# Gate and up projections by seven block products per unit in 18 of 22 units, the residual parked in HBM, and the activation's high and low part both made on VectorE

## Chip, cores and metric

The kernel runs on one core of one Trainium2 chip. The metric is the device time of one execution in microseconds (us), lower is better. Before the change three runs took 2184.09, 2180.16 and 2182.79 us: median 2182.79.

## What is computed

One inference step of a decoder trunk of two layers, model width 1024, over 512 prompt tokens and 32 sample tokens (8 sequences of 4), all in float32. The kernel treats them as one set of T = 544 tokens.

```
x = x + 0.5*swiglu(rmsnorm(x, n1), ffn1_gu, ffn1_down)        # swiglu(h): (silu(gate)*up) @ w_down
h = rmsnorm(x, n_mix)                                         # gate, up = split(h @ w_gu), each 2816 wide
x = x + concat(gated linear attention(h), window attention(h)) @ w_out
x = x + 0.5*swiglu(rmsnorm(x, n2), ffn2_gu, ffn2_down)        # final rmsnorm after the last layer
```

The outputs are the normed x of both token sets, the new attention states and the new key and value caches. There are four feed-forward halves (two in each layer), and in each of them the gate and up projections multiply a 544x1024 activation by a 1024x5632 weight. The change is about these.

## The kernel before

**Layout.** Features lie on the 128 partitions and tokens on the free axis. x is 8 tiles of 128x544 in SBUF. A float32 product is made of three TensorE products: each operand is split into a high part (rounded to fp32r) and a low part (the rest), and `product` (L374) issues w_hi by x_hi, w_lo by x_hi and w_hi by x_lo, each for two token halves of TH = 272 columns: 6 matmuls for a block of 128x128 weights.

**Weights** come as a stream of chunks of 128x1024 (8 blocks, 512 KB). SyncE loads a chunk into one of two buffers w_raw (L351). ScalarE copies it to w_hi (`high_part`, L740 to L745), one of four slots. GpSimd subtracts to w_lo (L366). TensorE waits for `lo_ready`, and a slot is written again when `chunk_done` says that TensorE has left it.

**A feed-forward half** (`ffn_half`, on each engine) has 44 gate and up chunks (22 units f, each one gate and one up chunk of 48 matmuls), then 8 output tiles of the down projection (three chunks each, 132 matmuls). For a unit VectorE scales the gate from PSUM by 1/rms (L1029), ScalarE takes its silu (L786), VectorE multiplies up and gate twice, once rounded into act_hi (L1034) and once in full into a_buf (L1036), and subtracts for act_lo (L1039). Each of the first three reads PSUM and one tile of SBUF; L1039 reads two tiles of SBUF. The down projection's output is scaled by 0.5 and 1/rms (L1046) and added to x (L1050), and `boundary` makes the next h_hi and h_lo (`new_h`, L989 and L992) and sums squares (L1003). `norm_sum` adds them over partitions on TensorE (L444), ScalarE takes the root (L762), and VectorE the reciprocal (L1008). The first product of a half starts once five of the eight tiles of h are made, and norm_sum comes behind it.

**The mixer** (both attention groups) lies between the halves. An order of steps written out by hand (`mixer_steps`) interleaves its 19 input projections, attention pieces and the output projection.

**What sets the order.** Every engine has one queue of instructions, worked off in order, and semaphores between the engines. SyncE's queue holds all the weight loads, ScalarE's the others.

Of the kernel before, what the change touches and what calls it, by code (L numbers as in the profile page):

```python
# [17 lines left out]
F32 = mybir.dt.float32  # L18
F32R = mybir.dt.float32r
# [5 lines left out]
P = 128  # L25
# [31 lines left out]
CH_ALL = DEPTH * CH_LAYER + RING  # L57
assert CH_LAYER % RING == 0 and CH_IN % RING == 0
# [94 lines left out]
def trunk(nc, xT, stream, gains, lparams, wa2, cos_t, sin_t, swa_mask, samp_mask, gla_mask,  # L153
# [14 lines left out]
    with ctx:  # L168

        x = sb("x", [P, KT, T])  # L170
        h_hi = sb("h_hi", [P, KT, T], F32R)
        h_lo = sb("h_lo", [P, KT, T], F32R)
        arena = plan["at"]
        act_hi = sb("act_hi", [P, FT, T], F32R)
        act_lo = sb("act_lo", [P, FT, T], F32R)

        w_raw = sb("w_raw", [P, RAW, KT * P])
        w_hi = sb("w_hi", [P, RING, KT * P], F32R)
        w_lo = sb("w_lo", [P, RING, KT * P], F32R)

# [3 lines left out]
        sq_buf = sb("sq_buf", [P, 2, T])  # L184
        ssum = sb("ssum", [P, T])
        s_ring = sb("s_ring", [P, 4, 2, P])
        ones = sb("ones", [P, P])
        ident = sb("ident", [P, P])
        lp = sb("lp", [P, 44])
# [8 lines left out]
        LG, BG, GG, SG, SK, SKS = 0, 24, 26, 30, 34, 42  # L198
# [63 lines left out]

        def s_tile(u):

            return (g_buf, sq_buf)[u % 2][:, :, :].rearrange("p a n -> p (a n)")[:, 0:1024]
# [32 lines left out]
        up_used = sem("up_used")  # L298
        act_ready = sem("act_ready")
        down_used = sem("down_used")  # L300
# [39 lines left out]
        N_LOADS = 9  # L340

# [3 lines left out]
        @block.sync  # L345
        def _(sp):
            with sp.Fori(0, CH_ALL // RING) as i:
                for q in range(RING):

                    sp.wait_ge(lo_ready, i * RING + (q + 1 - RAW + RING))  # L350
                    sp.dma_start(w_raw[:, q % RAW, :], stream[i * RING + q]).then_inc(raw_loaded[q % RAW], 16)  # L351
# [8 lines left out]
        def _(pool):  # L360
            pool.memset(ones[:, :], 1.0).then_inc(ones_set, 1)
            pool.sem_inc(lo_ready, RING)
            with pool.Fori(0, CH_ALL // RING) as i:
                for q in range(RING):
                    pool.wait_ge(hi_ready, i * RING + (q + 1))
                    pool.tensor_tensor(w_lo[:, q, :], w_raw[:, q % RAW, :], w_hi[:, q, :].bitcast(F32),  # L366
                                       ALU.subtract).then_inc(lo_ready, 1)


        @block.tensor  # L370
        def _(pe):
            pe.sem_inc(chunk_done, RING)
# [11 lines left out]
            def model_tile(dst, chunk, slot, hb=None):  # L384

                pe.wait_ge(lo_ready, chunk + (1 + RING))
                for k in range(KT):
                    if hb is not None and k >= 5:
                        pe.wait_ge(h_ready, hb + (k + 1))
                    ins = product(dst, slot, k * P, h_hi[:, k, :], h_lo[:, k, :], k == 0, k == KT - 1)  # L390
# [6 lines left out]

            def ffn_half(l, half):
                ch = l * CH_LAYER + half * (CH_FFN + CH_MIX)
                fb = l * (2 * FT) + half * FT  # L400
                hb = l * (3 * KT) + half * 2 * KT
                pe.wait_ge(h_ready, hb + 5)
                for q in range(4):
                    if q == 3:
                        pe.wait_ge(norm_root, l * 3 + (half * 2 + 1))
                    model_tile(pair(q), ch + q, q, hb if q == 0 else None).then_inc(chunk_done, 1)
                    if q == 0:
                        norm_sum(l * 3 + half * 2)
# [1064 lines left out]
```

## Time and profile before

| | us |
|---|---|
| runs (three) | 2184.09, 2180.16, 2182.79 |
| median | 2182.79 |
| profiled execution, first to last instruction (span) | 2178.1 |
| TensorE busy in the span | 2116.3 (97%) |
| VectorE, ScalarE, GpSimd busy | 811.9 (37%), 581.5 (27%), 800.7 (37%) |

The profile is of one execution; it has no time but the span, and the median of the runs is 4.7 us above that. A busy share is an average over all stages. A row of the list of groups gives line, engine, operation, output and inputs, shape, count, then busy time in us, mean time of one in ns, then idle time of the engine before it and who ended it. A matmul's duration of some 290 ns is its passage, not the distance to the next one, since matmuls overlap: the rate has to be read from a stretch of them.

### The profile page before, as it was taken

The page shows a single profiled execution, that of the slowest core. Times are in us where ns is not written, and L with a number is a line of the kernel's source. Part 1 is how long each engine was busy: PE and PEld are TensorE (multiplying, and loading weights), DVE is VectorE, ACT ScalarE, POOL GpSimd, SP SyncE. Part 2 cuts the span into 40 slices and gives each one's busy share as a digit, 9 for nine tenths or more (in the row PEclk, how much of TensorE's full clock was granted, in tenths as well). Part 3 has the DMA queues.
Part 4 walks back from the last instruction along what each step waited for, and adds up shares of the span by engine and source line. Part 5 has one row for each costly group of instructions (what it writes and reads, how often), then busy time and mean ns, then how long its engine had stood idle before and what let it go on. Part 6 is the DMA issues. An engine that isn't in the chain of part 4 may idle for free.

```text
span 2178.1 us, 40378 instructions
## 1 busy us (share of the span) xinstructions
PE 2116.3 (97%) x16718; PEld 2078.8 (95%) x16718; DVE 811.9 (37%) x1125; ACT 581.5 (27%) x795; POOL 800.7 (37%) x337
## 2 busy tenths in 40 slices
PE   6999999999999999999999999999999999999996
PEld 6999999998889999999999999999898999999996
DVE  5222222486257222222332222226754452222224
ACT  3222222235233222222232222222532322222222
POOL 3333344432113333344433333444221233444443
PEclk9999999999889999999999999999997999999998
DMA  4222222421212222222222222233221122222222
GB/s 137 90 87 87 87 87 97 132 78 50 81 51 78 87 88 88 88 93 97 89 87 87 87 88 88 96 96 123 69 90 39 61 88 87 87 87 87 92 92 99
DMA packets 56869, 190.53 MB, mean 87 GB/s; under 512 B 8976, under 2 KB 10672, under 8 KB 56240
## 3 DMA queue, kind: packets, MB, share of 16 engines
q1 hardware_dynamic: 48960, 176.31, 25.0%
q10 hardware_dynamic: 7824, 13.00, 1.8%
q8 instruction: 63, 1.03, 0.2%
q14 instruction: 22, 0.18, 0.0%
HBM read 184.37 MB, written 6.95 MB: 88 GB/s over the span
## 4 chain that ended last, share of the span: by engine, by line
PE 92%; DVE 6%; issue 1%; ACT 0%; DMA 0%; DVEq 0%; ACTq 0%
PE ps L379 84%; DVE h_hi L989 2%; PE ps L538 1%; DVE ssum L1003 1%; PE ps L651 1%; PE ps L527 1%; DVE h_lo L992 1%; PE ps L444 1%; PE ps L645 1%; PE ps L690 1%; PE ps L718 0%; PE ps L510 0%; DVE x L1323 0%; PE ps L679 0%; PE ps L704 0%
## 5 line engine op out<-in xcount | busy, mean ns | idle before, releaser
L366 POOL TENSOR_TENSOR w_lo<-w_raw,w_hi 128x1024 fp32r<-128x1024 f32 x332 | 800.3, 2411 | 1359.4 <-ACT w_hi L745 1345.2
L379 PE MATMUL ps<-h_hi,w_hi 128*128 128x272 f32 x3424 | 718.8, 291 | 23.8 <-DVE h_lo L992 22.1
L379 PE MATMUL ps<-h_lo,w_hi 128*128 128x272 f32 x3424 | 712.9, 290 | 0.0
L379 PE MATMUL ps<-h_hi,w_lo 128*128 128x272 f32 x3424 | 710.8, 289 | 0.0
L745 ACT ACTIVATE w_hi<-w_raw 128x1024 fp32r<-128x1024 f32 x328 | 347.5, 1060 | 1349.2 <-PE ps L379 1349.1
L379 PEld LDWEIGHTS ps<-h_hi,w_hi 128*128 128x128 f32 x3424 | 544.1, 190 | 28.8 <-issue 24.8
L379 PEld LDWEIGHTS ps<-h_hi,w_lo 128*128 128x128 f32 x3424 | 543.4, 190 | 0.0
L379 PEld LDWEIGHTS ps<-h_lo,w_hi 128*128 128x128 f32 x3424 | 538.9, 190 | 0.0
L379 PE MATMUL ps<-act_lo,w_hi 128*128 128x272 f32 x1408 | 291.6, 289 | 0.0
L379 PE MATMUL ps<-act_hi,w_hi 128*128 128x272 f32 x1408 | 291.2, 288 | 0.0
L379 PE MATMUL ps<-act_hi,w_lo 128*128 128x272 f32 x1408 | 290.4, 288 | 0.0
L1034 DVE TENSOR_TENSOR act_hi<-ps,g_buf 128x544 f32 x88 | 63.8, 725 | 605.3 <-ACT g_buf L786 605.3
L379 PEld LDWEIGHTS ps<-act_hi,w_hi 128*128 128x128 f32 x1408 | 221.5, 188 | 0.0
L379 PEld LDWEIGHTS ps<-act_hi,w_lo 128*128 128x128 f32 x1408 | 221.4, 189 | 0.0
L379 PEld LDWEIGHTS ps<-act_lo,w_hi 128*128 128x128 f32 x1408 | 219.8, 189 | 0.0
L1046 DVE SCALAR_TENSOR_TENSOR a_buf<-ps,rs 128x544 f32<-128x544 f32 x32 | 23.2, 725 | 363.9 <-PE ps L379 363.9
L1029 DVE TENSOR_TENSOR g_buf<-ps,rs 128x544 f32<-128x544 f32 x88 | 63.8, 725 | 154.9 <-PE ps L379 154.3
L989 DVE TENSOR_SCALAR h_hi<-x,lp 128x544 fp32r<-128x544 f32 x48 | 97.8, 2039 | 1.9
L1039 DVE TENSOR_TENSOR act_lo<-a_buf,act_hi 128x544 f32 x88 | 76.3, 867 | 10.8
L1036 DVE TENSOR_TENSOR a_buf<-ps,g_buf 128x544 f32<-128x544 f32 x88 | 62.9, 715 | 0.0
L786 ACT ACTIVATE g_buf<-g_buf 128x544 f32<-128x544 f32 x88 | 56.5, 643 | 0.0
L992 DVE SCALAR_TENSOR_TENSOR h_lo<-x,lp,h_hi 128x544 fp32r<-128x544 f32 x48 | 41.7, 869 | 1.7
(213 smaller groups left out, 1246.8 us busy)
## 6 DMA issues: line engine op xcount, KB each, us to landing
w_raw<-stream SPq DMA_DIRECT2D x332, 512.0 KB, 3.4
x<-xT ACTq DMA_DIRECT2D x8, 272.0 KB, 6.3
y_d<-x SPq DMA_DIRECT2D x8, 272.0 KB, 2.1
s<-s_d ACTq DMA_DIRECT2D x2, 1024.0 KB, 4.9
s_s_d<-s ACTq DMA_DIRECT2D x2, 1024.0 KB, 4.6
kc<-kc_d ACTq DMA_DIRECT2D x2, 512.0 KB, 5.2
vc<-vc_d ACTq DMA_DIRECT2D x2, 512.0 KB, 6.6
k_s_d<-kc_d ACTq DMA_DIRECT2D x2, 496.0 KB, 8.9
```

The costliest lines, as they stand in the source:

```text
L366: pool.tensor_tensor(w_lo[:, q, :], w_raw[:, q % RAW, :], w_hi[:, q, :].bitcast(F32), ALU.subtract).then_inc(lo_ready, 1)
L379: ins = pe.matmul(dst[:, hf, :], w[:, slot, cols], r[:, hf * TH:(hf + 1) * TH], start=first and w is w_hi and r is rhs_hi, stop=last and r ...
L444: ins = pe.matmul(dst[:, hf, :], ones[:, :], squares[:, hf * TH:(hf + 1) * TH], start=True, stop=True)
L745: act.activation(w_hi[:, q % RING, :], w_raw[:, q % RAW, :], ACT.Copy).then_inc(hi_ready, 1)
L786: act.activation(g_buf[:, q, :], g_buf[:, q, :], ACT.Silu).then_inc(silu_done, 1)
L989: dve.tensor_scalar(h_hi[:, n, :], x[:, n, :], gain, None, ALU.mult).then_inc(h_step, 1)
L992: dve.scalar_tensor_tensor(out=h_lo[:, n, :], in0=x[:, n, :], scalar=gain, in1=h_hi[:, n, :].bitcast(F32), op0=ALU.mult, op1=ALU.subtract) ...
L1029: dve.tensor_tensor(halves(g_buf[:, q, :]), pair(2 * q), halves(rs[:, :]), ALU.mult).then_inc(gate_scaled, 1)
L1034: dve.tensor_tensor(halves(act_hi[:, i * 2 + q, :]), pair(2 * q + 1), halves(g_buf[:, q, :]), ALU.mult)
L1036: dve.tensor_tensor(halves(a_buf[:, q, :]), pair(2 * q + 1), halves(g_buf[:, q, :]), ALU.mult).then_inc(up_used, 1)
L1039: dve.tensor_tensor(act_lo[:, i * 2 + q, :], a_buf[:, q, :], act_hi[:, i * 2 + q, :].bitcast(F32), ALU.subtract).then_inc(act_ready, 1)
L1046: dve.scalar_tensor_tensor(out=halves(a_buf[:, n % 2, :]), in0=pair(n % 4), scalar=0.5, in1=halves(rs[:, :]), op0=ALU.mult, op1=ALU.mult). ...
```

## The change

Of the 22 units in each half the first 4 (PLAIN) are made as before, with 8 chunks. The other 18 (NST) are made by one level of Strassen's scheme in Winograd's form. The 2x2 blocks of weights are A11, A12 (gate, first and second half of the 1024 features) and A21, A22 (up), each 128 x 512; those of the activations are B11, B12, B21, B22 (feature half by token half). Seven products of 12 matmuls (4 feature tiles by 3 parts, 272 columns) take the place of 96 matmuls: 84.

- **Weights of a unit.** SyncE loads four blocks of 256 KB. VectorE makes four sums of 128x512: S1 = A21+A22 (into PSUM), S3 = A21+A11, S2 = S1+A11 (into PSUM) and S4 = S2+A12 (S1 and S2 are read from PSUM). ScalarE makes the high part of all seven operands. GpSimd makes five low parts (A11, A12, S4, S3, A22), VectorE two (S1, S2).
- **Activations.** At the start of a half VectorE makes B and its four combinations T1 to T4 (`rhs_full`), ScalarE the high parts (`rhs_high`, 7x272 columns), VectorE the low parts (`rhs_low`): once for each of the 4 pairs of feature tiles, between the plain units.
- **Outputs.** The products go to six PSUM banks, three for a unit. ScalarE copies two (272 columns) to a_buf, VectorE makes five sums of 272 columns. ScalarE takes the silu in two pieces.
- **Activation.** VectorE writes gate times up twice, rounded to the high part and in full to a_buf, both inputs in SBUF, and subtracts for the low part.
- **x** is written to HBM (x_park) behind the loads of the first unit and read back behind the last unit: 8 transfers of 272 KB each way, for each half. Its place is used by other tiles.
- 1/rms is put into B and into the plain units' gate and up, so the down projection needs one instruction for each tile (scale by 0.5 and add) in place of two.
- The loop over the two layers is written out on all engines.

The core of the diff. TensorE, with the operands in the order A11, S1, S2, A12, S4, S3, A22:

```diff
+            def unit_product(half, v, op):
+                right, at, fresh = PRODUCTS[op]
+                j, r = OPS.index(op), RHS.index(right)
+                hi, lo = operand(w_hi, j), operand(w_lo, j)
+                for k in range(KH):
+                    for w, x in ((hi, 0), (lo, 0), (hi, 1)):
+                        ins = pe.matmul(bank(v, at), w[:, k * P:(k + 1) * P], rhs[half][:, k, x, r, :],
+                                        start=fresh and k == 0 and w is hi and x == 0,
+                                        stop=k == KH - 1 and x == 1, skip_group_check=not fresh)
+                ins.then_inc(prod_done, 1)
+            def window(l, half, v, i=None):
...
+                for op in OPS:
+                    if op in POOL_LOW:
+                        pe.wait_ge(pool_low, n * 5 + (POOL_LOW.index(op) + 1))
+                    else:
+                        pe.wait_ge(dve_low, n * 2 + (1 if op == "S1" else 2))
...
+                    elif op == "S3":
+                        pe.wait_ge(v_made, n + 1)
+                    elif op == "A22":
+                        pe.wait_ge(top_silu, n + 1)
+                    unit_product(half, v, op)
```

ScalarE, for unit v, with the high parts of unit v + 1 (`coming`):

```diff
+                act.wait_ge(prod_done, n * 7 + 1)
+                act.wait_ge(u3_made, n + U3_LEAD)
+                act.activation(a_buf[:, 1, 0:TH], bank(v, 0), ACT.Copy).then_inc(copied, 1)
+                coming("A11")
+                act.wait_ge(prod_done, n * 7 + 2)
+                act.wait_ge(right_made, n + U3_LEAD)
+                act.activation(a_buf[:, 1, TH:T], bank(v, 2), ACT.Copy).then_inc(copied, 1)
+                coming("S1")
+                coming("S2")
+                act.wait_ge(prod_done, n * 7 + 4)
...
+                act.activation(g_buf[:, 0, 0:TH], bank(v, 0), ACT.Silu).then_inc(top_silu, 1)
+                coming("A12")
+                coming("S4")
+                act.wait_ge(t_made, n + 1)
+                act.activation(g_buf[:, 0, TH:T], g_buf[:, 0, TH:T], ACT.Silu).then_inc(silu_done, 1)
+                coming("S3")
+                coming("A22")
```

A high part waits until its slot is free (the same operand's product of the unit before); those of S1 and S2 wait for the sums S2 and S4. GpSimd makes its five low parts in the order A11, A12, S4, S3, A22 when the high part is there. VectorE (`left_up` waits for product 7 of the unit before and adds one of its PSUM banks and ssum into g_buf, 272 columns):

```diff
+            def act_full(l, half, f, dst, i=None):
...
+                dve.tensor_tensor(dst[0], g_buf[:, 0, :], g_buf[:, 1, :], ALU.mult)
+                dve.tensor_tensor(a_buf[:, 0, :], g_buf[:, 0, :], g_buf[:, 1, :], ALU.mult).then_inc(a_made, 1)
+            def act_low(l, half, f, dst, i=None):
...
+                dve.tensor_tensor(dst[1], a_buf[:, 0, :], dst[0].bitcast(F32), ALU.subtract).then_inc(act_ready, 1)
+            def window(l, half, v, last=False, i=None):
...
+                    left_up(l, half, v - 1, i)
...
+                act_full(l, half, f - 1, dst, i)
+                if not last:
+                    unit_sum(l, half, v + 1, "S1", i)
+                    unit_sum(l, half, v + 1, "S3", i)
+                act_low(l, half, f - 1, dst, i)
+                if not last:
+                    unit_sum(l, half, v + 1, "S2", i)
+                    unit_sum(l, half, v + 1, "S4", i)
+                dve.wait_ge(prod_done, n * 7 + 3)
...
+                dve.tensor_tensor(ssum[:, 0:TH], bank(v, 1), a_buf[:, 1, 0:TH], ALU.subtract).then_inc(v_made, 1)
+                if not last:
+                    unit_low(l, half, v + 1, "S1", i)
+                    unit_low(l, half, v + 1, "S2", i)
+                dve.wait_ge(prod_done, n * 7 + 5)
...
+                dve.tensor_tensor(g_buf[:, 0, TH:T], bank(v, 2), ssum[:, 0:TH], ALU.subtract).then_inc(t_made, 1)
+                dve.wait_ge(prod_done, n * 7 + 6)
...
+                dve.tensor_tensor(ssum[:, TH:T], bank(v, 1), a_buf[:, 1, 0:TH], ALU.subtract).then_inc(u3_made, 1)
...
+                dve.tensor_tensor(g_buf[:, 1, TH:T], ssum[:, TH:T], a_buf[:, 1, TH:T],
+                                  ALU.subtract).then_inc(right_made, 1)
```

VectorE at the start of a half (`rhs_full` is two instructions of 544 columns and four of 272, `rhs_low` one of 1904), and the down projection:

```diff
+                plain_gate(l, half, 0)
+                rhs_full(l, half, 0)
+                plain_up(l, half, 0)
+                act_full(l, half, 0, act_of(half, 0))
+                rhs_full(l, half, 1)
+                rhs_low(l, half, 0)
+                act_low(l, half, 0, act_of(half, 0))
+                plain_gate(l, half, 1)
+                rhs_full(l, half, 2)
+                rhs_low(l, half, 1)
+                rhs_full(l, half, 3)
+                rhs_low(l, half, 2)
+                plain_up(l, half, 1)
+                act_full(l, half, 1, act_of(half, 1))
+                rhs_low(l, half, 3)
+                act_low(l, half, 1, act_of(half, 1))
+                plain_gate(l, half, 2)
+                unit_sum(l, half, 0, "S1")
+                unit_sum(l, half, 0, "S3")
+                unit_sum(l, half, 0, "S2")
+                unit_sum(l, half, 0, "S4")
...
-                    dve.scalar_tensor_tensor(out=halves(a_buf[:, n % 2, :]), in0=pair(n % 4), scalar=0.5,
-                                             in1=halves(rs[:, :]), op0=ALU.mult,
-                                             op1=ALU.mult).then_inc(down_used, 1)
-                    dve.wait_ge(down_used, l * (2 * KT) + (half * KT + n + 1 + 4))
-                    dve.tensor_tensor(x[:, n, :], x[:, n, :], a_buf[:, n % 2, :], ALU.add).then_inc(x_ready, 1)
+                    dve.scalar_tensor_tensor(out=halves(x[:, n, :]), in0=pair(DOWN_PAIR[n % 4]), scalar=0.5,
+                                             in1=halves(x[:, n, :]), op0=ALU.mult,
+                                             op1=ALU.add).then_inc(x_ready, 1)
```

In the plain units TensorE's chunk q (3 or more) waits for the gate or up of chunk q - 3 to be out of PSUM.

## Rows read from the trace of the kernel before

**Rows 1.** The page: the span and TensorE's busy time.

```profile
span 2178.1 us, 40378 instructions
PE 2116.3 (97%) x16718; PEld 2078.8 (95%) x16718; DVE 811.9 (37%) x1125; ACT 581.5 (27%) x795; POOL 800.7 (37%) x337
```

**Rows 2.** Stretch table of the unit stage: length, busy by engine, clock, DMA.

```profile
718.00:742.00 24.00, 24.00 (x193) 24.00 (x193) 5.86 (x9) 5.33 (x6) 9.52 (x5) 1.00 0.28 88
```

**Rows 3.** Chain that ended last: start us, us, what.

```profile
697.58 390.87 PE ps L379 x3120
1088.44 1.76 issue
...
1096.49 0.92 PE ps L444 x4
1097.40 390.87 PE ps L379 x3120
...
2157.72 0.73 DVE x L1050
2158.46 0.02 issue
2158.48 2.48 DVE h_hi L989
```

**Rows 4.** Groups of the page: the costs of one weight chunk and of one silu.

```profile
L366 POOL TENSOR_TENSOR w_lo<-w_raw,w_hi 128x1024 fp32r<-128x1024 f32 x332 | 800.3, 2411 | 1359.4 <-ACT w_hi L745 1345.2
L745 ACT ACTIVATE w_hi<-w_raw 128x1024 fp32r<-128x1024 f32 x328 | 347.5, 1060 | 1349.2 <-PE ps L379 1349.1
L786 ACT ACTIVATE g_buf<-g_buf 128x544 f32<-128x544 f32 x88 | 56.5, 643 | 0.0
```

**Rows 5.** Timeline of VectorE, then of GpSimd, at one unit (start us, us).

```profile
717.43 0.72 DVE L1034 TENSOR_TENSOR act_hi<-ps,g_buf 128x544 f32 x1 [7.07 <-ACT g_buf L786]
718.08 0.71 DVE L1036 TENSOR_TENSOR a_buf<-ps,g_buf 128x544 f32<-128x544 f32 x1
718.91 0.86 DVE L1039 TENSOR_TENSOR act_lo<-a_buf,act_hi 128x544 f32 x1
...
716.79 2.39 POOL L366 TENSOR_TENSOR w_lo<-w_raw,w_hi 128x1024 fp32r<-128x1024 f32 x1 [3.62 <-ACT w_hi L745]
```

**Rows 6.** One line's durations, ns, minimum/median/maximum.

```profile
L1143 DVE TENSOR_TENSOR shuf<-shuf,sin_s x10: 724/2257/2652, 436.3 to 1541.4; 128x544 f32<-128x544 f32 x10
```

**Rows 7.** Timeline at a down tile: VectorE, then GpSimd.

```profile
405.47 0.73 DVE L1050 TENSOR_TENSOR x<-x,a_buf 128x544 f32<-128x544 f32 x1
...
405.85 2.60 POOL L366 TENSOR_TENSOR w_lo<-w_raw,w_hi 128x1024 fp32r<-128x1024 f32 x1 [2.13 <-ACT w_hi L745]
```

**Rows 8.** Timeline at the kernel's start: VectorE, then GpSimd.

```profile
8.02 0.79 DVE L992 SCALAR_TENSOR_TENSOR h_lo<-x,g_first,h_hi 128x544 fp32r<-128x544 f32 x1
8.72 2.64 DVE L989 TENSOR_SCALAR h_hi<-x,g_first 128x544 fp32r<-128x544 f32 x1
...
15.92 0.72 DVE L1003 TENSOR_TENSOR ssum<-ssum,sq_buf 128x544 f32<-128x544 f32 x1
16.56 2.58 DVE L989 TENSOR_SCALAR h_hi<-x,g_first 128x544 fp32r<-128x544 f32 x1
...
8.70 4.85 POOL L366 TENSOR_TENSOR w_lo<-w_raw,w_hi 128x1024 fp32r<-128x1024 f32 x2 [7.75 <-ACT w_hi L962]
16.48 2.36 POOL L366 TENSOR_TENSOR w_lo<-w_raw,w_hi 128x1024 fp32r<-128x1024 f32 x1 [2.93 <-ACT w_hi L962]
```

**Rows 9.** Groups by shape, VectorE and ScalarE: 512 and 256 columns.

```profile
L1067 DVE SCALAR_TENSOR_TENSOR g_buf<-ps,m_swa 128x512 f32<-128x512 f32 x4 | 2.8, 692 | 0.7 <-PE ps L510 0.6
L1182 DVE COPY qS<-ps 128x256 f32<-128x256 f32 x16 | 6.7, 420 | 6.6 <-PE ps L538 6.3
L918 ACT ACTIVATE oG<-ps 128x256 f32<-128x256 f32 x16 | 5.3, 380 | 18.7 <-PE ps L651 18.7
```

**Rows 10.** Timeline after a norm sum: ScalarE's root, VectorE's reciprocal.

```profile
697.61 0.72 ACT L762 ACTIVATE rs<-ps,eps 128x544 f32<-128x544 f32 x1 [0.58 <-PE ps L444]
698.36 3.55 DVE L1008 RECIPROCAL rs<-rs 128x544 f32<-128x544 f32 x1 [2.02 <-ACT rs L762]
```

**Rows 11.** DMA issues: KB each, median us to landing.

```profile
w_raw<-stream SPq DMA_DIRECT2D x332, 512.0 KB, 3.4
s_s_d<-s ACTq DMA_DIRECT2D x2, 1024.0 KB, 4.6
```

More of the change, by code:

```diff
@@ L346, in _, with whole @@
         def _(sp):
[L347 to L351, printed above, removed]
+            def whole(l, p, c):
+                n = l * PL_LAYER + p
+                if n >= RAW:
+                    sp.wait_ge(lo_ready, n + 1 - RAW)
+                sp.dma_start(w_raw[:, p % RAW, :], stream[l * CH_LAYER + c]).then_inc(raw_loaded[p % RAW], 16)
@@ new lines, in block, with after_sum, after_low @@
+            def block(l, half, v, name):
+                part = 0 if name in ("A11", "A21") else WB
+                src = l * CH_LAYER + half * (CH_FFN + CH_MIX) + 2 * (PLAIN + v) + (name[1] == "2")
+                done = blk_loaded[name + "ab"[v % 2] if name == "A22" else name]
+                sp.dma_start(source(name, v, half), stream[src, :, part:part + WB]).then_inc(done, 16)
+            def after_sum(n, name):
+                sp.wait_ge(sum_made, n * 4 + SUMS.index(name) + 1)
+            def after_low(n, name):
+                sp.wait_ge(pool_low, n * 5 + POOL_LOW.index(name) + 1)
@@ L730, in _ @@
             pe.wait_ge(start_loaded, 32)
-            with pe.Fori(0, DEPTH) as l:
+            for l in range(DEPTH):
                 ffn_half(l, 0)
@@ L1043, in evacuate @@
[L1043 to L1050 removed]
+                dve.wait_ge(rs_ready, l * 3 + (half * 2 + 1))
@@ new lines, in ffn_half @@
+                plain_up(l, half, 2)
+                act_full(l, half, 2, act_of(half, 2))
+                unit_low(l, half, 0, "S2")
+                act_low(l, half, 2, act_of(half, 2))
+                plain_gate(l, half, 3)
+                window(l, half, 0)
+                dve.wait_ge(x_parked, l * (2 * KT * 16) + (half + 1) * (KT * 16))
+                with dve.Fori(0, (NST - 2) // 2) as i:
+                    for v in (1, 2):
+                        window(l, half, v, i=i)
+                window(l, half, NST - 1, last=True)
@@ L1336, in _ @@
                 dve.wait_ge(x_loaded[n], 16)
-                new_h(n, g_first[:, n:n + 1], 0, 0)
-            with dve.Fori(0, DEPTH) as l:
+                new_h(n, g_first[:, n:n + 1], 0, 0, x_end, h_end, a_buf)
+            for l in range(DEPTH):
                 ffn_half(l, 0)
```

556 lines of the change are left out of this document (427 added, 129 removed).

## The prediction

> **What bounds the kernel now.** I read the page first: TensorE is busy for 97% of the span [rows 1]. Then the stretch table of a feed-forward half: no gap, clock 1.00 (2.4 GHz), the others at 22 to 40% [rows 2]. Then the chain that ended last: each half is one unbroken run of 3120 matmuls in 390.87 us [rows 3], so 125.3 ns for a matmul. A chunk of 48 takes 6.01 us and a unit of 96 takes 12.03 us; 44 chunks take 264.6 us. TensorE bounds the half, and a matmul less is 125 ns less only as long as nobody else is late. Last I looked at what VectorE and GpSimd do to each other, because the change leans on both.
>
> **VectorE and GpSimd take turns.** Of VectorE's three long instructions of a unit, those that read PSUM and one tile of SBUF take 0.72 us with GpSimd running beside them; the third, with two SBUF inputs, takes 0.86 and ends 0.59 us after GpSimd's instruction (716.79 + 2.39 = 719.18) [rows 5]. Another with two SBUF inputs takes 0.72 alone and up to 2.65 [rows 6]: it waits until GpSimd's has ended, then streams. The other way round GpSimd waits too: started 0.38 us into an add with two SBUF inputs it takes 2.60 in place of 2.39, and ends 2.25 us after the add's end [rows 7]. So a GpSimd instruction of 1024 columns blocks for 2.25 us, its first 0.15 blocks nobody. Who comes next: GpSimd's at 8.70 was asked for while VectorE's from 8.02 still ran, and VectorE's next (8.72) then waited it out (2.64); 16.48 against 16.56 went the same way [rows 8]. VectorE doesn't keep its turn from one instruction to the next; first asked is first served.
>
> **Part by part.** *Matmuls.* Each unit of 18 loses 12 of 96: 12 x 125.3 ns = 1.50 us, 10.52 us a unit, 4 x 18 x 1.50 = 108 us if TensorE never waits. That 12 matmuls in a row go to one PSUM bank, where before two took turns, no row shows; below nothing is excluded by the 272 columns, above I bound it by the slack found below.
>
> *Prices.* VectorE: 512 columns 0.69, 256 columns 0.42, so 272 some 0.44 [rows 9], 544 0.72; a next instruction with no wait between starts 0.64 after (718.08 less 717.43) [rows 5], so 0.61 for 512 and 0.36 for 272; one that waits for its predecessor starts 0.12 after its end (718.91 less 718.79) [rows 5]. ScalarE: from 1060 for 1024 and 643 for 544 [rows 4], 512 is 0.61; 272 is 0.38 [rows 9]. GpSimd with 512 columns no row shows: from below half of 2.41 [rows 4], 1.20; from above, with twice the 0.15 of rows 7 as a fixed part, 1.36. I take 0.15 as fixed and half of the rest: 1.28, of which 1.13 block. The Trainium skill ("GPSIMD Engine Reference", 3.1, Elementwise) gives 4497 ns for 2048 columns; with this trace's 2.41 for 1024 that is 1.37 for 512 as an estimate, by which the sum below would be some 27 us higher; no run here shows it.
>
> *A window in steady state.* Count from the end of VectorE's sum v_made (0), which TensorE's S3 waits for. TensorE: S3 and A22 issue from 0.04 to 3.05; product 6 is done at 1.7, product 7 at 3.2 (last matmul's passage 0.29). ScalarE has behind it the high part of S1, then S2 (to 0.26), silu (0.64), A12 (1.26), S4 (1.87), silu, S3 (2.9), A22 (3.9), next A11 (5.7). GpSimd: A12's low part 1.34 to 2.62. VectorE: two low parts (one PSUM input each, free of turns) to 1.22, 272-sums to 1.58 and 2.17; `right` has two SBUF inputs and waits for GpSimd, to 2.92; left_up 3.2 to 3.67. Now every instruction of VectorE has two SBUF inputs and GpSimd always has one asked for: S4's low part to 4.05, act_full's first to 4.64, S3's low to 5.77, act_full's second to 6.36, A22's low to 7.49, sum S1 to 8.05, A11's low to 9.18, sum S3 to 9.73. Then nobody is in the way (GpSimd's next needs a high part that waits for sum S2): act_low to 10.37, sum S2 to 10.98, sum S4 to 11.79, v_made at 12.15. **The window is 12.15 us by VectorE's queue, not 10.52**, and TensorE stands for 1.6 before S3. With 1.20 or 1.36 for GpSimd, five turns of 0.08 less or more make 11.75 or 12.55. A matmul could cost 19 ns more within that slack.
>
> How it gets there: a window entered without delay has only A22's and A11's low parts in the way and ends v_made at 7.9, where S3 was due at 7.5: 11.0 us. That lateness pushes ScalarE's parts behind S1 and S2, and so GpSimd's S4 and S3, into the next window. I take 11.0, 11.6, then 15 windows of 12.15; the last has no sums for a next unit and stays at 10.5: 215.4 for 18, before 216.5.
>
> *The plain units.* 1/rms is there 4.35 us after the second chunk starts (root to 698.33, then 3.55) [rows 3, 10]. From then VectorE has, up to `plain_up(1)`, 23.5 us of its own (4 rhs_full of 3.3, 3 rhs_low of 1904 columns at 2.1, the rest plain) and 4.2 of two GpSimd turns: ends at 32.2, where the seventh chunk was due at 30.1 (5 x 6.01). Gate 2 follows at 39.3 (4.8 own, 2.2 turn) with the eighth chunk due at 38.3; gate 3 at 47.7 (7.3 and 1.1) with the first window due at 45.3. Together **5.6 us** lost per half. Bounds: nothing lost if no turn is in the way; with each of GpSimd's seven plain and two unit turns in full, some 14.
>
> *x to HBM and back.* 8 x 272 KB each way on SyncE's queue; 1024 KB landed in 4.6 us [rows 11], so some 10 us each. Out: issued when the first unit's blocks are, behind the eighth plain low part; the second unit's first load waits for up 3 anyway. It takes 0.4 of the 11.0 above off the first window's slack. Back: behind the last unit; VectorE needs x 16.5 us later (132 matmuls), and the fifth down chunk, queued behind it, is due 23 us later and there by 18. Nothing; without that cover each us late is one us.
>
> *Ends of halves.* One add less: h_hi starts 0.76 earlier (2157.72) [rows 3], before GpSimd, but h_lo then waits for GpSimd; 0.6 at the kernel's end, nothing at others, where TensorE has the next chunk. Layers written out: 1.76 of issue at the loop's turn [rows 3] goes. In the first half, table loads on ScalarE bring 1/rms later: 1.7 more.
>
> **Sum.** Per half 5.6 + 215.4 - 216.5 = +4.5; four are +18; -0.6 - 1.8 + 1.7: +17.3. On the profiled execution's span 2178.1 that is 2195.4. The median is 4.7 above that span: **2200**. Of 108 us nothing is left, since a unit moves from TensorE's 12.03 to VectorE's 12.15.
>
> **Rivals.**
> *A, this one* (0.65), own range 2160 to 2245: GpSimd 1.20 with 2 us in the plain units gives 24 us (60 windows x 0.4) and 14 (4 x 3.6) less; 1.36 with 10 us gives 24 and 18 more, 2242.
> *B, TensorE stays the bound* (0.18), the other side. Place: between act_full and act_low. If VectorE keeps its turn over its five instructions in a row, v_made is at 5.6 to 6.9 and S3, due at 7.5, never waits: 10.52 a window. Against A: 60 x 1.63 + 4 x 1.6 = 104 less, and some 10 less in the plain units: 2086. It decides from 7.5 us: at most one and a half GpSimd turns. For it: VectorE's own work to v_made is only 5.0 of 7.5. Against it: rows 8, twice. The Trainium skill ("SBUF — State Buffer", Who interferes with whom) has whoever issues first take the shared pair for the whole instruction; by that, the trace agrees, B falls.
> *C, between* (0.17). Only A22's and A11's low parts are in the way in each window, as in the first: 11.0. 60 x 1.15 + 4 x 0.6 = 71 less than A: 2129. For it: how ScalarE's and GpSimd's order falls out hangs on tenths. Against: my second window is already late.
> *D, not what it says*: if matmuls in one bank were slower than 144 ns, A would rise by 5 us for each 1 ns on 5040 matmuls; in none of my numbers, within A's chance.
>
> **Numbers.** A measurement of this kernel tells 0.2% (4.4 us) from no change. A splits 0.09 faster, 0.08 same, 0.48 slower (its middle is 0.8% above, low end 1% below). B and C are faster. Faster 0.44, same 0.08, slower 0.48. The range leaves out B and A's tails: 2125 to 2245.
>
> **What would show it.** Right: windows in the unit stage near 12.15 us with TensorE idle 1.6 before the first matmul of S3, released by VectorE's ssum; act_full's and the first two sums' durations at 1.2 to 1.8 us in place of 0.7, each ending 0.6 after a GpSimd instruction; GpSimd's 128x512 at 1.28 (blocked ones longer); VectorE busy near 90% there. In the plain units TensorE idle before chunks seven and eight and the first window, some 6 us. x back from HBM before the first down tile is out. Wrong: TensorE without gaps and windows of 10.5 (B), or two long VectorE instructions a window and 11.0 (C); GpSimd's at 1.36 or more moves the window by 5 times the excess; a first window that waits for a weight block would say that the parked x is in the way.

## The result and the profile after

The kernel after took 2216.5 to 2219.1 us in three runs and 2211.9 in one, median 2217.0, against 2183.4 for the kernel before on the same chip: ratio 1.0152, 95% interval 1.013 to 1.0175. It is **slower by 1.5%**. The forecast was 2200, slower by 0.8%: the measured time lies inside the stated range, sign and main mechanism are right, and the change was forecast at half its size.

The page after, to be held against [rows 1], and its groups, against [rows 4]:

```profile
span 2215.7 us, 41466 instructions
PE 2047.8 (92%) x15854; PEld 1993.5 (90%) x15854; DVE 1496.3 (68%) x1941; ACT 798.2 (36%) x1381; POOL 988.0 (45%) x549
...
L590 PE MATMUL ps<-rhs,w_hi 128*128 128x272 f32 x4032 | 784.7, 291 | 98.8 <-DVE ssum L1437 87.4
...
L1374 DVE TENSOR_TENSOR a_buf<-g_buf 128x544 f32<-128x544 f32 x88 | 163.9, 1862 | 0.0
```

TensorE has less to do and stands for 8% of the span. Its largest wait, 87.4 us, is for VectorE's ssum (v_made), the one forecast. VectorE's multiplication into a_buf takes 1.86 us on average, where [rows 5] had 0.71.

A steady window, the timeline of VectorE and then of GpSimd, answers to [rows 5]. The last two rows show TensorE at S3, and a stretch of 15 such windows as [rows 2] had it (length, busy by engine, clock, DMA):

```profile
191.02 1.63 DVE L1373 TENSOR_TENSOR act<-g_buf 128x544 f32 x1 [0.41 <-DVE g_buf L1409]
192.57 1.81 DVE L1374 TENSOR_TENSOR a_buf<-g_buf 128x544 f32<-128x544 f32 x1
194.30 1.78 DVE L1344 TENSOR_TENSOR ps<-w_raw 128x512 f32<-128x512 f32 x1
196.00 0.68 DVE L1344 TENSOR_TENSOR s_tmp<-w_raw 128x512 f32<-128x512 f32 x1
196.60 0.71 DVE L1380 TENSOR_TENSOR act<-a_buf,act 128x544 f32 x1
...
198.56 0.43 DVE L1437 TENSOR_TENSOR ssum<-ps,a_buf 128x272 f32<-128x272 f32 x1
...
187.95 1.30 POOL L534 TENSOR_TENSOR w_lo<-w_raw,w_hi 128x512 fp32r<-128x512 f32 x1 [4.63 <-ACT w_hi L1004]
189.21 2.85 POOL L534 TENSOR_TENSOR w_lo<-s_tmp,w_hi 128x512 fp32r<-128x512 f32 x2
192.02 1.77 POOL L534 TENSOR_TENSOR w_lo<-rs,w_hi 128x512 fp32r<-128x512 f32 x1
193.76 1.76 POOL L534 TENSOR_TENSOR w_lo<-w_raw,w_hi 128x512 fp32r<-128x512 f32 x1
...
199.05 0.39 PE L590 MATMUL ps<-rhs,w_hi 128*128 128x272 f32 x1 [1.38 <-DVE ssum L1437]
...
101.90:284.28 182.38, 162.38 (x1260) 159.03 (x1260) 165.29 (x211) 81.46 (x166) 112.92 (x75) 1.00 0.26 84
```

The reader is to see the turns. GpSimd asks at 192.02 while VectorE's first multiplication still runs to 192.65, and needs 1.77 in place of 1.30; VectorE's second, asked for at 192.57, ends at 194.38, 0.59 after GpSimd's end at 193.79; and so on to the sum S1. Once GpSimd has nothing more to ask for (195.52), sums take 0.68 again. So three of VectorE's instructions are long, where the forecast had four. The stretch holds 15 windows of 84 matmuls: 182.38 / 15 = 12.16 us.

The plain stage (from the second chunk to the first window), once in each half, then the four first windows up to their S3, same columns:

```profile
30.21:79.58 49.37, 44.18 (x338) 43.74 (x337) 45.95 (x52) 17.79 (x19) 13.59 (x6) 0.97 0.26 89
712.58:762.50 49.92, 44.25 (x338) 43.81 (x337) 45.92 (x52) 16.48 (x17) 13.57 (x6) 0.97 0.26 88
1120.05:1169.86 49.81, 42.97 (x339) 42.30 (x337) 46.00 (x52) 18.35 (x19) 13.64 (x6) 0.99 0.25 88
1797.98:1846.18 48.20, 44.25 (x339) 43.81 (x337) 46.01 (x52) 16.48 (x17) 13.62 (x6) 0.96 0.25 91
79.58:89.73 10.15, 9.30 (x61) 9.11 (x61) 8.79 (x10) 4.31 (x9) 6.16 (x4) 0.83 0.48 162
762.50:772.65 10.15, 9.31 (x61) 9.12 (x61) 8.38 (x10) 4.31 (x9) 5.93 (x4) 0.83 0.50 159
1169.86:1180.00 10.14, 10.14 (x59) 10.14 (x60) 8.71 (x10) 4.43 (x9) 5.80 (x4) 0.70 0.47 159
1846.18:1856.30 10.12, 8.01 (x60) 7.60 (x60) 7.96 (x10) 4.15 (x9) 5.72 (x4) 1.00 0.48 162
```

The 336 matmuls of the plain stage should keep TensorE busy for 42.1 us; they take up to 44.3, because part of them ran at the lower clock. The last four rows are 10.1 us each; the forecast had 7.95. In three of them S3 starts at the end of the row, whatever the clock was. In the third, at a clock of 0.70, TensorE has no gap and gets to S3 only 10.38 us after the first matmul.

And the mixers, norm sum to norm sum, first in the kernel before, then in the kernel after:

```profile
427.64:696.39 268.75, 259.14 (x2013) 241.87 (x2014) 168.14 (x290) 99.08 (x189) 66.73 (x28) 0.94 0.23 73
1494.70:1764.87 270.17, 260.58 (x2014) 243.16 (x2014) 168.10 (x290) 99.12 (x189) 66.71 (x28) 0.94 0.22 72
```

```profile
436.56:711.76 275.20, 263.36 (x2015) 245.58 (x2013) 170.28 (x289) 99.28 (x189) 66.79 (x28) 0.93 0.22 72
1525.85:1797.16 271.31, 261.74 (x2015) 244.00 (x2013) 168.13 (x289) 99.28 (x189) 66.76 (x28) 0.93 0.21 73
```

Where the 37.6 us between the two spans (2178.1 and 2215.7) lie, against the forecast's 17.3:

| part (all four halves, both mixers) | us, after less before | us, forecast |
|---|---|---|
| plain stages (197.3 less 169.1) | +28.2 | +22.4 |
| 18 units (872.4 less 866.0) | +6.4 | -4.4 |
| down projections | +1.2 | 0 |
| mixers | +7.6 | 0 |
| boundaries, layer turn, end | -6.0 | -2.4 |
| start of the first half | +0.2 | +1.7 |

### The profile page after: what moved, and what is told of

The parts are those of the page before. It is cut to its first block, busy times and chain, and to the rows that moved or that the text cites. A ratio compares the mean times of both kernels' runs of the same rounds, so it can differ in the third digit from the quotient of the medians.

```text
span 2215.7 us, 41466 instructions
## 1 busy us (share of the span) xinstructions
PE 2047.8 (92%) x15854; PEld 1993.5 (90%) x15854; DVE 1496.3 (68%) x1941; ACT 798.2 (36%) x1381; POOL 988.0 (45%) x549
## 4 chain that ended last, share of the span: by engine, by line
issue 50%; PE 18%; POOL 16%; DVE 12%; DMA 2%; DVEq 1%; ACT 1%; POOLq 0%; SPq 0%; ACTq 0%
PE ps L564 13%; POOL w_lo L526 10%; POOL w_lo L534 6%; PE ps L590 5%; DVE a_buf L1374 3%; DVE act L1380 1%; DMA w_raw<-stream 1%; DVE ps L1344 1%; DVE ssum L1437 1%; DVE b_tmp L1390 1%; DVE s_tmp L1344 1%; DVE g_buf L1409 1%; DVE rs L1306 0%; DVE act L1373 0%; DVE rhs L1402 0%
## 5 line engine op out<-in xcount | busy, mean ns | idle before, releaser
L590 PE MATMUL ps<-rhs,w_hi 128*128 128x272 f32 x4032 | 784.7, 291 | 98.8 <-DVE ssum L1437 87.4
L526 POOL TENSOR_TENSOR w_lo<-w_raw,w_hi 128x1024 fp32r<-128x1024 f32 x184 | 446.8, 2430 | 832.0 <-ACT w_hi L975 817.8
L590 PEld LDWEIGHTS ps<-rhs,w_hi 128*128 128x128 f32 x4032 | 642.5, 190 | 114.5 <-DVE ssum L1437 92.1
L590 PE MATMUL ps<-rhs,w_lo 128*128 128x272 f32 x2016 | 584.3, 290 | 0.0
L564 PE MATMUL ps<-act,w_hi 128*128 128x272 f32 x2816 | 467.3, 287 | 0.0
L534 POOL TENSOR_TENSOR w_lo<-w_raw,w_hi 128x512 fp32r<-128x512 f32 x180 | 281.2, 1569 | 344.3 <-ACT w_hi L1004 344.3
L564 PEld LDWEIGHTS ps<-act,w_hi 128*128 128x128 f32 x2816 | 397.2, 188 | 0.0
L590 PEld LDWEIGHTS ps<-rhs,w_lo 128*128 128x128 f32 x2016 | 383.9, 190 | 0.0
L564 PE MATMUL ps<-h_mid,w_hi 128*128 128x272 f32 x1728 | 307.1, 297 | 5.4 <-DVE g_buf L1363 3.8
L564 PE MATMUL ps<-act,w_lo 128*128 128x272 f32 x1408 | 293.0, 289 | 0.0
L1501 DVE SCALAR_TENSOR_TENSOR x_end<-ps,x_end 128x544 f32<-128x544 f32 x16 | 11.6, 725 | 192.8 <-PE ps L564 192.8
L1501 DVE SCALAR_TENSOR_TENSOR x_mid<-ps,x_mid 128x544 f32<-128x544 f32 x16 | 11.6, 725 | 190.7 <-PE ps L564 190.7
```

The costliest lines, as they stand in the source:

```text
L526: pool.tensor_tensor(w_lo[:, p % RING, :], w_raw[:, p % RAW, :], w_hi[:, p % RING, :].bitcast(F32), ALU.subtract).then_inc(lo_ready, 1)
L534: pool.tensor_tensor(operand(w_lo, j), source(op, v, half), operand(w_hi, j).bitcast(F32), ALU.subtract).then_inc(pool_low, 1)
L564: ins = pe.matmul(dst[:, hf, :], w[:, slot, cols], r[:, hf * TH:(hf + 1) * TH], start=first and w is w_hi and r is rhs_hi, stop=last and r ...
L590: ins = pe.matmul(bank(v, at), w[:, k * P:(k + 1) * P], rhs[half][:, k, x, r, :], start=fresh and k == 0 and w is hi and x == 0, stop=k == ...
L1501: dve.scalar_tensor_tensor(out=halves(x[:, n, :]), in0=pair(DOWN_PAIR[n % 4]), scalar=0.5, in1=halves(x[:, n, :]), op0=ALU.mult, op1=ALU.a ...
```

## Experiments

Eleven kernels. Spans and stages below are those of each kernel's one profiled execution. Times called measured are medians of its runs, and each ratio is to runs of the kernel before made beside them.

### GpSimd's low parts of the units shortened

```diff
-                    pool.tensor_tensor(operand(w_lo, j), source(op, v, half), ...
+                    pool.tensor_tensor(operand(w_lo, j)[:, 0:n], source(op, v, half)[:, 0:n], ...
```

Here n is the number of columns that are made; the low parts of the others are left out. With n = 16 first:

> Left out: GpSimd makes only the first 16 of the 512 columns of each low part in the 18 block-product units; all else as in the changed kernel. Theory (the turns with GpSimd hold VectorE up): act_full's two instructions and the first two sums fall to 0.7 us each, VectorE's sum v_made is ready before TensorE gets to S3, windows fall from 12.2 to 10.5 us, 17 gaps of 1.55 us in each half go: 17 x 4 x 1.55 = 105 us less than the changed kernel, some 2110. Rival 1 (VectorE's own work and waits on semaphores fill the window, the turns only overlap them): windows stay above 11.5, under 45 us less. Rival 2 (ScalarE's order, or the blocks' loads, set the window): TensorE waits as before, at another product.

Measured 2109.05 us, ratio 0.9668 (0.9651 to 0.9684). The stretch table of its unit stage has no gap:

```profile
92.00:260.00 168.00, 168.00 (x1340) 168.00 (x1339) 125.08 (x225) 90.43 (x176) 23.64 (x79) 1.00 0.31 100
```

So nothing else in the windows holds TensorE: not ScalarE, not the transfers, not seven products into few banks (168.00 / 1340 = 125.4 ns for a matmul, 125.3 before). Rival D falls. Then two middle sizes, 448 and 384, to see whether each turn has one price (the additive theory), or whether less lateness also means fewer turns, so that the window flips from long to short (the feedback theory):

> The kernel after, with GpSimd's five low parts of a unit over 448 of the 512 columns (left out: the low parts of the last 64 columns, so those products use old data there); all else as in the kernel after. GpSimd's instruction gets 0.14 us shorter (1.13 us that block for 512, in proportion). Additive theory, five turns in VectorE's way in each window: window 12.15 - 5 x 0.14 = 11.45 us, unit stage 206, total 2217 - 4 x 17 x 0.7 = 2169. Theory of feedback (a late window pushes GpSimd's low parts of S4, S3 and A22 into VectorE's next chain, so that less lateness also means fewer turns, as both edits together gave 10.5 where the sum of the single ones gave 10.9): window 11.2 or less, some windows without a gap, total 2150 or less.

> The same with 384 of 512 columns (left out: the low parts of the last 128). Additive theory: 5 x 0.28 us off, window 10.75 us with 0.2 us of gap before S3, total 2217 - 4 x 17 x 1.4 = 2122. Feedback theory: one regime or the other; here the short one, no gap before S3, window 10.52 us, unit stage 191, total 2109 as with 16 columns.

Measured 2167.16 us, ratio 0.9925 (0.9903 to 0.9946), and 2122.69, ratio 0.9731 (0.971 to 0.9753). The additive theory had 2169 and 2122, the feedback theory 2150 or less and 2109: **additive**. For 384, VectorE's timeline:

```profile
190.46 1.53 DVE L1374 TENSOR_TENSOR a_buf<-g_buf 128x544 f32<-128x544 f32 x1
191.91 1.51 DVE L1344 TENSOR_TENSOR ps<-w_raw,rs 128x512 f32<-128x512 f32 x1
```

1.81 went to 1.53 and 1.78 to 1.51: 0.28 less for each turn, as worked out from 1.13 us for 512 columns. The unit stage of the first half takes 218.5, 205.9, 194.6 and 191.4 us for 512, 448, 384 and 16 columns: 12.6 and 11.3 us less for the first two steps of 64 columns, then only 3.2 for all the other 368, since TensorE bounds again. Why five, where only three of VectorE's instructions are long: in the kernel after GpSimd's five run one behind another from 187.95 to 195.52 and S1 ends behind the last, so all five lengths lie in the window.

### ScalarE makes the activation's high part

```diff
-                dve.tensor_tensor(dst[0], g_buf[:, 0, :], g_buf[:, 1, :], ALU.mult)
...
+                act.wait_ge(a_made, n if i is None else n + i * 2)
+                act.activation(dst[0], a_buf[:, 0, :], ACT.Copy).then_inc(a_high, 1)
```

> Undoes one part of the change: the high part of the activation is made by ScalarE from a_buf (one instruction of 544 columns), so VectorE has one instruction with two SBUF inputs less for each unit. Theory of turns: GpSimd still gets all its turns between left_up and v_made, they only fall behind other instructions, so a window loses VectorE's own 0.6 us and not 1.8: 12.2 to 11.5, 66 x 0.65 = 43 us less, and 2 us for each half's plain units: about 2165. Rival (each instruction with two SBUF inputs costs a turn of its own): 1.8 less, windows at 10.5, some 2110. Second rival (ScalarE is too late with it, because its queue is in order): no gain or slower.

Measured 2157.74, ratio 0.989 (0.9874 to 0.9907), windows of 11.57 us: **one long instruction less on VectorE is 0.59 us less**. Its timeline shows that GpSimd's turns weren't saved but fell on the next instructions:

```profile
195.20 1.85 DVE L1384 TENSOR_TENSOR a_buf<-g_buf 128x544 f32<-128x544 f32 x1 [0.19 <-DVE g_buf L1419]
196.97 1.79 DVE L1355 TENSOR_TENSOR ps<-w_raw,rs 128x512 f32<-128x512 f32 x1
...
199.28 1.80 DVE L1390 TENSOR_TENSOR act<-a_buf,act 128x544 f32 x1
```

act_low, free in the kernel after (0.71), now meets GpSimd.

### VectorE's order: all sums and v_made ahead of act_low

```diff
-SUMS = ["S1", "S3", "S2", "S4"]
+SUMS = ["S1", "S2", "S3", "S4"]
...
                 dve.tensor_tensor(ssum[:, 0:TH], bank(v, 1), a_buf[:, 1, 0:TH], ALU.subtract).then_inc(v_made, 1)
+                act_low(l, half, f - 1, dst, i)
```

> Only VectorE's order in a window is changed: sums S1, S2, S3, S4, then v_made, then act_low (before: S1, S3, act_low, S2, S4, v_made), nothing left out; SyncE's wait for the block A11 goes with S3. Theory of turns: sum S2 reads PSUM and runs beside GpSimd's low part of A11 (0.6 less), and act_low lies behind v_made, off TensorE's path (0.64 less): windows of 10.8, 66 x 1.35 = 89 us less: about 2130. Rival (VectorE's total queue bounds the window, whatever its order): windows stay near 12.1, no change.

Measured 2166.91, ratio 0.9937 (0.992 to 0.9953), windows of 11.47: a miss, far above what I expected. Timeline of VectorE, then GpSimd:

```profile
209.77 1.81 DVE L1373 TENSOR_TENSOR a_buf<-g_buf 128x544 f32<-128x544 f32 x1
211.51 1.78 DVE L1343 TENSOR_TENSOR ps<-w_raw 128x512 f32<-128x512 f32 x1
213.32 0.70 DVE L1343 TENSOR_TENSOR ps<-ps,w_raw 128x512 f32<-128x512 f32 x1
...
210.97 1.76 POOL L533 TENSOR_TENSOR w_lo<-w_raw,w_hi 128x512 fp32r<-128x512 f32 x1
```

I had counted on hiding A11's low part beside S2, which reads PSUM. But GpSimd's instruction (210.97 to 212.73) had come before S1 ended (213.29), so S2 covered nothing. Only act_low's 0.64 us left the path.

### Both edits together

> The kernel after with both earlier edits: ScalarE makes the activation's high part (VectorE one long instruction less a unit) and VectorE sums in the order S1, S2, S3, S4, v_made, act_low. Turns theory with the gains independent: the first edit alone took the window from 12.16 to 11.57 us, the second to 11.47, so together 10.9, and the unit stage of a half 218.4 - 10.7 - 12.3 = 195.4 us, the kernel 2217 - 4 x 23 = 2125 (2115 to 2140). Rival, the gains overlap (what leaves VectorE's queue only brings its next instruction in front of another GpSimd turn, as the order alone showed when it gave 0.7 us and not 1.3): windows 11.2 to 11.5, 2145 to 2165. Rival, TensorE bound again: no gap before S3, windows 10.5, unit stage 191, 2105 to 2110 as with the short low parts.

Measured **2097.74**, ratio 0.9606 (0.9584 to 0.9627): below all three expectations. Unit stages of 191.2 to 192.3 us, and from 122 to 248 us TensorE was busy for all 126.00 us. VectorE, then GpSimd:

```profile
195.68 1.84 DVE L1383 TENSOR_TENSOR a_buf<-g_buf 128x544 f32<-128x544 f32 x1 [0.30 <-DVE g_buf L1418]
197.44 0.69 DVE L1354 TENSOR_TENSOR ps<-w_raw 128x512 f32<-128x512 f32 x1
...
195.65 1.29 POOL L534 TENSOR_TENSOR w_lo<-rs,w_hi 128x512 fp32r<-128x512 f32 x1
199.20 1.41 POOL L534 TENSOR_TENSOR w_lo<-w_raw,w_hi 128x512 fp32r<-128x512 f32 x1 [2.26 <-ACT w_hi L1004]
```

One of VectorE's instructions is long where the kernel after has three in a row. What differs is what GpSimd waits for: its A11 comes 2.26 us later, since ScalarE makes the activation's high part first, and so falls behind the sum S1; and A12, S4 and S3 (191.4 to 195.6) are over before VectorE starts its multiplication at 195.68. So the price of a turn adds up, but **the number of turns is set by who is late**. That reading fits the timelines of the single edits; which of the two shifts did more wasn't tried. In the unit stages of all four halves the two edits are worth 42.8 and 47.6 us alone and 106.1 together (872.4 less 829.5, 824.7 and 766.2).

That this kernel is faster than the one with 16 columns, whose unit stages are as short, is for the most part the mixers: of the 12.5 us between the two spans (2102.4 and 2089.9) the mixers hold 10.6 (547.4 less 536.8) and the plain stages 4.4 (191.5 less 187.1), while the unit stages are 2.3 longer.

### The plain stage without three of GpSimd's turns

```diff
+                    low(l, p, cols=KT * P if p < 5 else 16)
```

> The kernel after, but GpSimd makes only 16 of 1024 columns of the low parts of plain chunks 5, 6 and 7 of each half (left out: the rest of those low parts, so those products use old data there). All else, the 18 units too, is as in the kernel after, so the windows stay 12.15 us. Theory (the plain stage loses its time to VectorE standing behind GpSimd's turns, and the clock at half rate behind it follows from those stalls): the stage from the second chunk's start to the first window goes from 48.2 to 49.9 us to 43 to 45, granted clock 1.00 in the 10 us behind it in at least some halves, total 2217 - 4 x (5 to 7) = 2190 to 2197; the first window keeps its 10.1 us in place of 8.6, since it waits for the second unit's blocks of weights. Rival (VectorE's own 23.5 us of right operands are late even without turns): the stage stays above 47 us and the kernel above 2210.

Measured 2192.42, ratio 1.0031 (1.0018 to 1.0045), as expected. Its plain stages:

```profile
30.53:74.17 43.64, 42.45 (x338) 42.23 (x337) 39.94 (x52) 17.97 (x19) 7.10 (x6) 1.00 0.29 100
709.41:751.72 42.31, 42.31 (x338) 42.27 (x337) 39.59 (x51) 16.58 (x17) 7.10 (x6) 1.00 0.30 103
```

The other two halves take 44.66 and 43.23, TensorE busy 42.45 and 42.46: 173.8 us in place of 197.3; of the 28.2 us that the plain stages lose, 23.5 hang on these three instructions of each half. VectorE is busy 6 us less in each stage although its own work is the same. And the clock is back at 1.00: TensorE busy 42.3 to 42.5 us, 1.7, 1.9, 0.5 and 1.8 us less than after, together 6.0. The profiled execution took 2201.49 us, 9 more than the median; its two mixers took 552.3, the most of all.

The second of these plain stages has no stall left, and still the first window behind it brings S3 only after 10.5 us, with GpSimd's low parts of S4, S3, A22 and A11 in it.

### The first window

It is 2.2 us longer than forecast. VectorE stood 1.10 us there for a load, so x was parked ahead of the first unit's blocks, and then the second unit's A22 got a buffer of its own (it shares one with 1/rms, and its load waits for up 3).

```diff
-                unit_blocks(l, half, 0)
                 sp.wait_ge(h_ready, l * (3 * KT) + (half * 2 + 1) * KT)
...
+                unit_blocks(l, half, 0)
```

> Only SyncE's order is changed: x is written to HBM before the first unit's blocks are loaded, not behind them. If the parked x delays the second unit's blocks, VectorE's idle of 1.1 us before the first window's sum S1, released by w_raw's DMA, goes and the first window ends 1 to 2 us sooner: 4 to 8 us less in all. If the traffic of x costs nothing, no change (within 3 us). That the first window runs partly at a clock of 0.83 stays in both cases.

Measured 2214.1, ratio 1.0151 (1.0135 to 1.0168). VectorE still stands for the load, and the window is no shorter in three of the four halves (9.06 us in the fourth). The clock is at 1.00, which I had not expected:

```profile
83.46 1.66 DVE L1344 TENSOR_TENSOR ps<-w_raw,rs 128x512 f32<-128x512 f32 x1 [1.29 <-DMA w_raw<-stream]
...
79.19:89.34 10.15, 7.82 (x60) 7.61 (x61) 8.61 (x10) 4.19 (x9) 5.69 (x4) 1.00 0.46 157
```

The parked x isn't in the way. Then the buffer:

```diff
+                if op == "A22" and v == 1:
+                    return a22_own[half][:, :]
```

> The kernel after, but the second unit's block A22 goes into a buffer of its own in place of the one that holds 1/rms, so that its load doesn't wait for up 3; nothing left out. Theory (the first window is 10.15 us and not the 7.95 of the forecast because VectorE stands for that load): VectorE's idle 1.10 us before the second unit's first sum goes, the first window gets 1.1 us shorter in each half, total 2217 - 4.4 = 2212.6 (ratio 1.013). Rival (turns of GpSimd take up what the load gives free): first window stays at 10.0 to 10.2 us, 2217.

Measured 2216.15, ratio 1.015 (1.0128 to 1.0171): the rival was right. VectorE's timeline from the end of the plain stage:

```profile
80.56 1.82 DVE L1377 TENSOR_TENSOR a_buf<-g_buf 128x544 f32<-128x544 f32 x1
82.30 1.78 DVE L1347 TENSOR_TENSOR ps<-w_raw,a_own 128x512 f32<-128x512 f32 x1
84.00 1.78 DVE L1347 TENSOR_TENSOR s_tmp<-w_raw 128x512 f32<-128x512 f32 x1
85.70 1.80 DVE L1383 TENSOR_TENSOR act<-a_buf,act 128x544 fp32r<-128x544 f32 x1
```

The idle time before S1 is gone, and the sum S3, which took 0.68 after it, now takes 1.78: the turn that GpSimd had taken while VectorE stood now falls on VectorE. The window is 10.0 us in all four halves. Four turns lie in it.

### The layer loop written out in the kernel before

```diff
-            with pe.Fori(0, DEPTH) as l:
+            for l in range(DEPTH):
```

(on TensorE, ScalarE and VectorE).

> The kernel before with its loop over the two layers written out on TensorE, ScalarE and VectorE, as in the kernel after; nothing else. Theory: only the turn between the layers gets shorter, by the 1.8 us of issue there (7.88 us from the last down matmul to the norm sum, to about 6.0), the mixers stay 267.6 and 269.0 us: 2181.6, within 0.2% of before. Rival (writing the loop out also moves the mixers or the starts of halves, by code loading or otherwise, and is part of the 7.8 us that the mixers got longer): mixers longer by several us, total 2183 to 2190.

Measured 2182.63, ratio 1.0 (0.9989 to 1.001). The turn between the layers went from 7.88 to 6.35 us (last down matmul at 1093.29, norm sum at 1099.64), and the mixers:

```profile
427.75:701.24 273.49, 263.98 (x2014) 246.50 (x2014) 168.71 (x290) 99.10 (x189) 66.82 (x28) 0.93 0.22 72
1498.05:1766.92 268.87, 258.94 (x2013) 241.42 (x2013) 169.07 (x290) 99.08 (x189) 66.83 (x28) 0.94 0.22 73
```

The first is 4.7 us longer than before, the second 1.3 shorter, with no Strassen unit anywhere. The 4.7 are TensorE's busy time: 263.98 us where it was 259.14, for the same matmuls. Over all the profiled executions a mixer takes 268.4 us (both of the kernel with both edits) to 278.8 (the first of the one with 16 columns). TensorE is busy for 258.9 us in the first of the former and 266.9 in the latter, and the mean granted clock is 0.94 against 0.91: most of the scatter is matmuls at the lower clock.

### The version that beats both

The two edits on ScalarE and on the order, A22's buffer, and x parked first:

> Nothing left out: ScalarE makes the activation's high part, sums in the order S1, S2, S3, S4, the second unit's A22 in a buffer of its own, x parked ahead of the first unit's blocks. If the edits keep what they gave alone: 2097.7 less 4 x 0.7 for the first windows (their gap before S3 was 1.0 us in one half and 0.6 or less in the others), less some 1 to 3 us for the blocks, which then come later but are not waited for: 2093 to 2098, ratio 0.959. Rival: with the blocks of the first unit behind the parked x, VectorE's sums of the first unit wait for them: 2100 to 2105.

Measured 2093.75, ratio 0.9593 (0.9569 to 0.9617): 4% faster than the kernel before, and by its interval not apart from the two edits alone. Its unit stages are 190.2 us in all four halves, 18 x 10.52 = 189.4 and little else. With the two edits alone they were 6.1 us longer in all (766.2 and 760.1); that gain doesn't show in the spans (2089.9 and 2090.0), since the mixers took 6.8 us more in this execution. The first window of the first half, up to S3, is below even the forecast, with TensorE busy throughout:

```profile
77.21:84.81 7.60, 7.60 (x61) 7.60 (x62) 7.43 (x10) 5.79 (x12) 6.57 (x5) 1.00 0.16 56
```

## Why the prediction was right and wrong

**Right.** The bound moves to VectorE, by turns with GpSimd: 12.16 us a window against 12.15, TensorE standing 1.38 against 1.6, GpSimd's free 512 columns 1.28 to 1.30 against 1.28, blocked sums ending 0.56 to 0.59 after GpSimd. The Trainium skill's rule ("SBUF — State Buffer", Who interferes with whom) that the first to issue holds the shared pair for the whole instruction agrees with these rows, and rivals B and C fall. The estimate of 1.37 us for 512 columns that was worked out from the Trainium skill's figure ("GPSIMD Engine Reference", 3.1, Elementwise) doesn't agree: the row above has 1.30.

That the window agrees to a hundredth is partly luck. The working had four of VectorE's instructions long, act_full's two and the sums S1 and S3; in the window shown S3 takes 0.68. GpSimd's S4 and S3 low parts ran back to back (2.85 us) and not with act_full's first between them. So GpSimd was through 3.47 us before the end of v_made (198.99 less 195.52) and not 2.97, and VectorE had one instruction more to do behind it. The two differences, of half a microsecond each, cancel.

The stalls of the plain stages, forecast at 4 x 5.6 = 22.4 us, were 197.3 less 175.7 busy = 21.6, and 23.5 us of those stages hang on GpSimd's turns. They fell before the seventh chunk and the first window, and before the eighth chunk only in the third half (0.65 us). Parking x costs nothing that showed.

**Wrong: the size**, by 20.3 us of span (2215.7 less 2195.4). The steps that failed, largest first:

- *The first windows.* "a window entered without delay has only A22's and A11's low parts in the way and ends v_made at 7.9". What failed is the count of turns. GpSimd's low parts of S4 and S3 come due in this window too, four instructions in place of two, and VectorE stands for a load besides; v_made is at 10.15. Four times 2.2 is 8.8 us. It doesn't take a delay at the entry: with GpSimd's plain turns shortened, the second half was entered with no stall, and S3 still came after 10.5. I had named the load of a weight block as the sign that I was wrong here; it was in the trace, but taking it away gave nothing, since turns were behind it. Taking the turns away and leaving the load (16 columns) gave 8.1 to 8.9 us, and the kernel with all the edits has 7.6: the turns hold the larger part and the load some of the rest. The second window took 12.17 where I had 11.6, some 0.6 in each half, 2 in all.
- *The mixers*, left out of the sum, so counted at nothing: 7.6 us. Their length isn't fixed. The rows above have TensorE busy for 525.1 us in both mixers after and 519.7 before, for the same matmuls, so 5.4 of the 7.6 are slower matmuls (granted clock 0.93 against 0.94). The rest is waiting: at one step of the attention TensorE waited 2.26 us for VectorE after, and not at all before (the rows stand below). The kernel before with its loop written out shows 4.7 us of such scatter in one mixer, and in the eleven kernels with the changed halves the two mixers together take 536.8 to 552.3 us, where the kernel before had 538.9. So the change doesn't have to lengthen them; whether it made a lower clock there more frequent isn't settled. The mixers' code is the same in both but for the names of buffers.
- *TensorE's clock in the plain stage.* I priced a stall at its own length. Behind the stalls part of the matmuls ran at 1.2 GHz: 175.7 us busy against 169.7 with the stalls taken away, so 6.0 us. In the first windows behind it the lower clock cost next to nothing, since TensorE would have waited for v_made anyway: 10.15 at 0.83 and at 1.00, and 0.2 more at 0.70, where no wait was left.
- *The other way:* boundaries and end gave 6.0 us in place of 2.4. At the end h_hi takes 0.50 where [rows 3] had 2.48, since GpSimd is idle there: the changed kernel no longer loads and splits four chunks past the last one, which the number of chunks says (L366 has x332 in [rows 4], after it is 184 whole chunks for 2 x 92) and I passed over. The first half started 0.2 us later and lost no 1.7 by table loads: 1/rms was there 5.65 us after its second chunk started, 4.70 in the second half, but its plain stage was no longer (49.37 and 49.92). Against that, the down projections took 0.3 us more in each half, 1.2 in all, which I have not explained.

The chances (0.48 slower, 0.44 faster) left much to B and C. The rows that spoke against B, a turn lost between two instructions in a row, held in every window; it deserved less than 0.18.

TensorE's timeline at that step of the mixer, before and then after:

```profile
478.36 1.14 PE L510 MATMUL ps<-kS,qS 64*128 64x256 f32 x8
479.43 1.09 PE L527 MATMUL ps<-ident,g_buf 128*128 128x128 f32 x8
```

```profile
487.29 1.14 PE L737 MATMUL ps<-kS,qS 64*128 64x256 f32 x8
490.69 0.52 PE L754 MATMUL ps<-ident,g_buf 128*128 128x128 f32 x3 [2.26 <-DVE qS L1635]
```

## What to carry to other kernels

Before work is moved onto VectorE beside a busy GpSimd, count VectorE's instructions with two SBUF inputs and GpSimd's in the same window: each of GpSimd's that gets between them costs almost its whole length, here 1.13 of 1.28 us for 512 columns, and five of them in a window turned a gain of 108 us into a loss. What helped here is to take one such instruction off VectorE's chain and to make GpSimd's come due while VectorE reads PSUM or waits; two edits of this kind were worth 59 and 50 us alone and 119 together. A stall of TensorE is to be priced with the slower matmuls behind it, here 6.0 us behind 21.6 of stalls, and the first window of a stage with its own count of turns.

## What the runs showed of the hardware that I had not expected

A stall of 2.82 us in the plain stage was followed by matmuls at half rate; the timeline of TensorE there, in the kernel after (pairs of matmuls that take 0.41 us at full clock take 0.66 to 0.82):

```profile
60.23 0.41 PE L564 MATMUL ps<-h_end,w_hi 128*128 128x272 f32 x2
63.46 0.82 PE L564 MATMUL ps<-h_end,w_hi 128*128 128x272 f32 x2 [2.82 <-DVE g_buf L1363]
64.08 0.66 PE L564 MATMUL ps<-h_end,w_lo 128*128 128x272 f32 x2
```

It is not settled by the length of one stall alone. Before the first windows TensorE had stood 2.37, 3.78, 2.79 and 2.06 us, and the clock in them was 0.83, 0.83, 0.70 and 1.00; without three of GpSimd's turns it had stood 1.19 and 2.22 before the first and the third, and the clock in them was 1.00 and 0.83.
